# Layer 0's first pairs on x times weight and scale, GpSimd on one pair's shift sums and the first modulation job

## The chip, the cores and the metric

The kernel runs on one core of a Trainium2 chip, in one launch. A core has TensorE (PE in the profile), VectorE (DVE), ScalarE (ACT), GpSimd (POOL) and SyncE (SP, which here only issues DMAs), each with a program of its own; they wait for each other by semaphores. The metric is the time of the core on the device in microseconds, here the median of three runs.

## The reference

Two layers of a decoder. Each has a SwiGLU FFN, a mixer (retention beside sliding-window attention) and a second FFN, each on a normalised and modulated input:

```python
h = x * rsqrt(mean(x*x) + eps) * weight           # rmsnorm
h = h * (1 + scale) + shift                       # modulate
x = x + 0.5 * gate * ((silu(h @ Wg) * (h @ Wu)) @ Wd)
```

x has 512 tokens by 1024. Shift, scale and gate are nine vectors of 1024 a layer, `silu(c) @ w_ada + b_ada`, so they need 37.7 MB of weights a layer. The FFN's inner width is 2816, so 22 column tiles of gate and 22 of up. What the change uses is that the row factor and the shift can be taken out of the product: `h @ W = rstd * ((x * weight * (1 + scale)) @ W) + shift @ W`. The left product needs only the scale vector; rstd is one factor a token, and `shift @ W` one number a column (the "shift sums").

## The kernel before

Activations stand transposed, features on the 128 partitions, 8 tiles (KT) of 512 tokens. Every fp32 operand is split in a rounded high part and the remainder, and `product` makes three matmuls of 128x512 for one tile. A *unit* is one weight tile of 128 columns: 8 tiles, 24 matmuls. A *pair* is two units, of an FFN the gate and the up column. ScalarE makes a weight unit's high part (`split_weights`, L568) and VectorE the low part (L943); TensorE waits for `lo_ready`. A unit's weights come through the two `raw` buffers, so the load of a pair waits for the split of the pair before. In FFN, 11 up pairs make a half, then 4 pairs of `down` add to x; there are two halves. Behind each up pair VectorE and ScalarE evict it (SiLU, product, split again).

In every later stage the first two pairs run on x times weight and scale (`first_pairs`, `first_pair`, `deferred_pairs`), while the norm's factor is made; GpSimd makes the shift sums of both (`shift_products`, L489 to L497). In `norm_tile` VectorE multiplies a tile of x with the factor, ScalarE adds the shift and rounds (`norm_hi`, L625), VectorE makes the remainder (`norm_lo`, L1025).

Layer 0's first FFN is different: with `l < 1` all pairs run on the finished h. The start therefore is serial: 8 blocks of w_ada for the scale (`first_rows` on TensorE for some columns, `first_sum` on VectorE for the rest, L1273), the columns of scale and the gain (`first_columns`, L1292 to L1298, L1004), 8 blocks for the shift, its columns, then high and low parts of h (L785, L1336), then `pair_by_tile` with pair 0, in which TensorE takes tiles as they come.

The other modulation vectors come in *jobs* of 256 columns of w_ada, 28 own ones a layer and 8 for the next layer's first FFN. ScalarE issues the two loads of a job, VectorE makes eight multiply-adds (L953, L955), a transpose and a reduction (L965, L967), 5.3 us in all, behind an up pair or a down pair. TensorE *folds* a group of jobs with one matmul (`fold_jobs`, L1653), VectorE stores the result with the bias in `mod` (`ada_store`, L974). `GATE_JOBS` and `MIX_JOBS` say how many own jobs the first two folds cover; `fold_jobs` waits until the last of them is reduced. Each engine's order is written out by hand.

## Time and profile before

| | |
|---|---|
| median of three runs | 2506.55 us (2506.16 to 2508.14) |
| the profiled execution | 2506.7 us, of which the trace spans 2504.9 |
| TensorE busy | 2472.0 us (99%) |
| VectorE busy | 1501.5 us (60%) |
| ScalarE busy | 872.2 us (35%) |
| GpSimd busy | 210.3 us (8%) |
| DMA | 307.31 MB, mean 123 GB/s |

The busy time of an engine is the sum of its instructions' spans in the trace. Of the chain that ended last 94% is TensorE. What a change does to the time is so read from TensorE's timeline: where it waits, and for whom.

### The profile page before, as it was taken

The page shows a single profiled execution, that of the slowest core. Times are in us where ns is not written, and L with a number is a line of the kernel's source. Part 1 is how long each engine was busy: PE and PEld are TensorE (multiplying, and loading weights), DVE is VectorE, ACT ScalarE, POOL GpSimd, SP SyncE. Part 2 cuts the span into 40 slices and gives each one's busy share as a digit, 9 for nine tenths or more (in the row PEclk, how much of TensorE's full clock was granted, in tenths as well). Part 3 has the DMA queues.
Part 4 walks back from the last instruction along what each step waited for, and adds up shares of the span by engine and source line. Part 5 has one row for each costly group of instructions (what it writes and reads, how often), then busy time and mean ns, then how long its engine had stood idle before and what let it go on. Part 6 is the DMA issues. An engine that isn't in the chain of part 4 may idle for free.

```text
span 2504.9 us, 35621 instructions
## 1 busy us (share of the span) xinstructions
PE 2472.0 (99%) x11468; PEld 2012.8 (80%) x11468; DVE 1501.5 (60%) x2297; ACT 872.2 (35%) x1326; POOL 210.3 (8%) x151
## 2 busy tenths in 40 slices
PE   7999999999999999999999999999999999999998
PEld 5888888877788878888878888887777888788887
DVE  5677778677643477533467677877775435633332
ACT  3222333555423343222332223345553323331332
POOL 0013002000000040000140000210100002200001
PEclk9999999999999999999999999999999999999999
DMA  6665664222134336433336656532222343333332
GB/s 246 195 188 173 187 181 148 86 66 59 53 92 133 94 91 196 140 101 100 102 97 198 186 174 197 165 116 78 59 59 65 95 134 93 88 106 88 96 105 80
DMA packets 488916, 307.31 MB, mean 123 GB/s; under 512 B 9000, under 2 KB 480376, under 8 KB 488184
## 3 DMA queue, kind: packets, MB, share of 16 engines
q1 hardware_dynamic: 420816, 238.73, 32.2%
q10 hardware_dynamic: 68008, 67.48, 8.5%
q8 instruction: 41, 0.67, 0.1%
q14 instruction: 51, 0.42, 0.1%
HBM read 299.89 MB, written 6.29 MB: 122 GB/s over the span
## 4 chain that ended last, share of the span: by engine, by line
PE 94%; DVE 2%; issue 1%; ACT 1%; DMA 0%; DVEq 0%; SPq 0%; ACTq 0%
PE ps_proj L1600 28%; PE ps_proj L1602 28%; PE ps_proj L1601 28%; PE ps_mid L1870 1%; PE ps_mid L1766 1%; PE ps_o L1787 1%; PE ps_mid L1817 1%; PE ps_mid L1819 1%; PE ps_mid L1818 1%; PE ps_mid L1774 1%; PE ps_mid L1862 1%; DMA sb_scratch<-in_x 0%; DVE sb_scratch L1017 0%; PE ps_small L1593 0%; ACT sb_w_hi L568 0%
## 5 line engine op out<-in xcount | busy, mean ns | idle before, releaser
L1600 PE MATMUL ps_proj<-sb_a_hi,sb_w_hi 128*128 128x512 f32 x1908 | 745.5, 391 | 2.2 <-ACT sb_scratch L681 1.7
L1602 PE MATMUL ps_proj<-sb_a_hi,sb_w_lo 128*128 128x512 f32 x1908 | 742.8, 389 | 0.0
L1601 PE MATMUL ps_proj<-sb_a_lo,sb_w_hi 128*128 128x512 f32 x1908 | 742.8, 389 | 0.0
L568 ACT ACTIVATE sb_w_hi<-sb_raw 128x1024 fp32r<-128x1024 f32 (+1 forms) x388 | 430.9, 1110 | 849.1 <-PE ps_proj L1602 816.2
L943 DVE TENSOR_TENSOR sb_w_lo<-sb_raw,sb_w_hi 128x1024 fp32r<-128x1024 f32 (+1 forms) x388 | 514.1, 1325 | 323.2 <-ACT sb_w_hi L568 315.4
L1600 PE MATMUL ps_proj<-sb_h_hi,sb_w_hi 128*128 128x512 f32 x1212 | 480.1, 396 | 6.0 <-DVE sb_h_lo L1025 3.9
L1602 PE MATMUL ps_proj<-sb_h_hi,sb_w_lo 128*128 128x512 f32 x1212 | 472.4, 390 | 0.0
L1601 PE MATMUL ps_proj<-sb_h_lo,sb_w_hi 128*128 128x512 f32 x1212 | 472.2, 390 | 0.0
L1600 PEld LDWEIGHTS ps_proj<-sb_a_hi,sb_w_hi 128*128 128x128 f32 x1908 | 358.5, 188 | 78.7 <-ACT sb_scratch L681 3.0
L1602 PEld LDWEIGHTS ps_proj<-sb_a_hi,sb_w_lo 128*128 128x128 f32 x1908 | 358.4, 188 | 74.6
L1601 PEld LDWEIGHTS ps_proj<-sb_a_lo,sb_w_hi 128*128 128x128 f32 x1908 | 358.6, 188 | 74.3 <-issue 0.5
L1600 PEld LDWEIGHTS ps_proj<-sb_h_hi,sb_w_hi 128*128 128x128 f32 x1212 | 227.6, 188 | 66.4 <-issue 14.0
L1602 PEld LDWEIGHTS ps_proj<-sb_h_hi,sb_w_lo 128*128 128x128 f32 x1212 | 227.6, 188 | 48.5
L1601 PEld LDWEIGHTS ps_proj<-sb_h_lo,sb_w_hi 128*128 128x128 f32 x1212 | 227.7, 188 | 45.3
L955 DVE SCALAR_TENSOR_TENSOR sb_scratch<-sb_scratch,sb_c_act 128x256 f32<-128x256 f32 x448 | 223.7, 499 | 16.1
L471 POOL TENSOR_TENSOR sb_scratch<-sb_scratch 128x512 f32<-128x512 f32 x36 | 61.3, 1702 | 1567.1 <-ACT sb_scratch L579 1567.1
L1097 DVE SCALAR_TENSOR_TENSOR sb_x_or_values<-ps_proj,sb_half_gate,sb_x_or_values 128x512 f32 (+1 forms) x80 | 60.0, 750 | 198.5 <-PE ps_proj L1602 196.9
L1121 DVE TENSOR_TENSOR sb_scratch<-sb_scratch,ps_proj 128x512 f32<-128x512 f32 x82 | 56.4, 688 | 173.7 <-PE ps_proj L1602 173.5
L681 ACT ACTIVATE sb_scratch<-ps_proj 128x512 f32<-128x512 f32 x82 | 49.0, 598 | 303.8 <-PE ps_proj L1602 303.8
L752 ACT ACTIVATE sb_scratch<-sb_scratch,sb_small 128x256 f32<-128x256 f32 x128 | 63.1, 495 | 0.0
L1010 DVE SCALAR_TENSOR_TENSOR sb_h_lo<-sb_x_or_values,sb_gain,sb_h_hi (+1 forms) x40 | 58.7, 1467 | 5.6 <-ACT sb_h_hi L614 5.0
L1124 DVE TENSOR_TENSOR sb_a_lo<-sb_scratch,sb_a_hi 128x512 f32 (+1 forms) x82 | 56.1, 684 | 0.0
(210 smaller groups left out, 1824.6 us busy)
## 6 DMA issues: line engine op xcount, KB each, us to landing
sb_raw<-in_ffn_w_up SPq DMA_DIRECT2D x176, 512.0 KB, 3.8
sb_scratch<-in_w_ada ACTq DMA_DIRECT2D x128, 512.0 KB, 4.2
sb_raw<-in_w_in SPq DMA_DIRECT2D x100, 512.0 KB, 3.8
sb_raw<-in_ffn_w_down SPq DMA_DIRECT2D x64, 704.0 KB, 4.5
sb_raw<-in_w_branch_swa SPq DMA_DIRECT2D x16, 512.0 KB, 3.6
sb_raw<-in_w_branch_ret SPq DMA_DIRECT2D x16, 512.0 KB, 3.6
sb_raw<-in_w_out SPq DMA_DIRECT2D x16, 512.0 KB, 3.5
sb_scratch<-in_w_ada SPq DMA_DIRECT2D x10, 512.0 KB, 7.4
```

What stands on the lines that cost most here:

```text
L471: pool.tensor_tensor(square_sum, square_sum, squares[:, k % 2, :], ALU.add).then_inc(sq_used, 1)
L568: act.activation(Whi[s][:, 0:n], raw[s][:, 0:n], ACT.Copy).then_inc(hi_ready, 1)
L752: last = act.activation(p, p, ACT.Exp, bias=neg_m[w][:, n:n + 1], scale=HD ** -0.5, accum_out=row_sum[w][:, n:n + 1])
L943: dve.tensor_tensor(Wlo[s][:, 0:n], raw[s][:, 0:n], Whi[s][:, 0:n].bitcast(F), ALU.subtract).then_inc(lo_ready, 1)
L955: ins = dve.scalar_tensor_tensor(ada_acc, ada_raw[s][:, k % 4, :], col, ada_acc, ALU.mult, ALU.add)
L1010: dve.scalar_tensor_tensor(Hlo[:, k, :], XV[:, k, :], gain[:, bass.ds(k, 1)], Hhi[:, k, :].bitcast(F), ALU.mult, ALU.subtract).then_inc(gx ...
L1097: dve.scalar_tensor_tensor(XV[:, m, :], pA[s][:, :], half_gate[:, bass.ds(m, 1)], XV[:, m, :], ALU.mult, ALU.add).then_inc(bank_free[s], 1)
L1121: dve.tensor_tensor(work, side, pA[1][:, :], ALU.mult).then_inc(bank_free[1], 1)
L1124: dve.tensor_tensor(Alo[:, i, :], work, Ahi[:, i, :].bitcast(F), ALU.subtract).then_inc(act_lo, 1)
L1600: pe.matmul(bank, Whi[s][:, w], hi, start=first, stop=False)
L1601: pe.matmul(bank, Whi[s][:, w], lo, start=False, stop=False)
L1602: return pe.matmul(bank, Wlo[s][:, w], hi, start=False, stop=last)
```

## The change

In layer 0 too, pairs 0 and 1 now run on x times weight and scale. Pair 2 is the one taken tile by tile, with the finished h, and pairs 0 to 3 move out of the loop. The shift sums of pair 0 are made by TensorE (`kept_columns`, 16 matmuls of one column, with copies of the weights that SP loads a second time into `kept`), those of pair 1 by GpSimd, which then also makes the first job's multiply and add. Pair 0 is evicted behind the last tile of pair 2, then come the splits of pair 3, then pair 2's and pair 1's evictions; pair 1 has `side_1` and `work_1` of its own, and the three pairs have three pairs of PSUM banks. x is loaded in four parts and copied by ScalarE alone. The shift's 8 blocks are summed by VectorE in 1024 columns, none by TensorE. The jobs are shared out anew: 13 own ones before the second half instead of 14, the last own one and its fold in the second FFN instead of in the mix stage.

```diff
@@ -48,10 +48,9 @@
 LAYER_GATED = LAYER_PAIRS - UNGATED
 
 JOBS, FIRST_JOBS = 36, 8
-SCALE_PE, SHIFT_PE, FIRST_BUFS = 6, 4, 9
-ACT_COPIES, FIRST_AHEAD = (5, 6, 7), 3
-HALF_JOBS = (JOBS - FIRST_JOBS) // 2
-GATE_JOBS, MIX_JOBS = HALF - 2, HALF + 4
+SCALE_PE, FIRST_BUFS = 4, 9
+HALF_JOBS = HALF + KT // 2 - 2
+GATE_JOBS, MIX_JOBS = HALF - 3, HALF + 5
...
+                if n < TT:
+                    sp.dma_start(xtok[:, n, :], x[0, P * n:P * (n + 1), :]).then_inc(x_in[n], 16)
+                if n == KT - 1:
+                    load(0, 0, up_v[0][0, 0, 0])
+                first_block(n)
+                if n == KT - 1:
+                    load(0, 1, up_v[0][0, 1, 0])
+                if n == KT + TT - 1:
+                    for s in range(2):
+                        load(1, s, up_v[0][0, s, 1])
+            sp.wait_ge(xt_ps, 2 * TT)
+            sp.wait_ge(ssq_done, TT)
+            def keep(p):
+
+                for s in range(2):
+                    sp.dma_start(kept[p][s].rearrange("p (k c) -> p k c", c=P), up_v[0][0, s, p]).then_inc(kept_in[p][s], 16)
+
+            keep(0)
+            for s in range(2):
+                load(2, s, up_v[0][0, s, 2])
+            keep(1)
...
+            pool.wait_ge(first_mod, 1)
...
+            for s in range(2):
+                pool.wait_ge(kept_in[1][s], 16)
+                shift = mod[:, 0:KT].unsqueeze(2).broadcast_to([P, KT, P])
+                st.mark(pool.tensor_tensor(shift_tmp.rearrange("p (k c) -> p k c", c=P), kept[1][s].rearrange("p (k c) -> p k c", c=P), shift, ALU.mult))
+                st.wait()
+                for n in (UP_UNIT // 2, UP_UNIT // 4):
+                    st.mark(pool.tensor_tensor(shift_tmp[:, 0:n], shift_tmp[:, 0:n], shift_tmp[:, n:2 * n], ALU.add))
+                    st.wait()
+                pool.tensor_tensor(shift_acc[2 + s], shift_tmp[:, 0:P], shift_tmp[:, P:2 * P], ALU.add).then_inc(shift_made, 1)
+                pool.wait_ge(shift_made, 3 + s)
+            for s in range(2):
+                pool.wait_ge(ada_in[s], 16)
+            st.mark(pool.tensor_tensor(ada_both.rearrange("p (k c) -> p k c", c=256), ada_both.rearrange("p (k c) -> p k c", c=256),
+                                       c_act[:, :].unsqueeze(2).broadcast_to([P, KT, 256]), ALU.mult))
+            st.wait()
+            for n in (1024, 512):
+                st.mark(pool.tensor_tensor(ada_both[:, 0:n], ada_both[:, 0:n], ada_both[:, n:2 * n], ALU.add))
+                st.wait()
+            pool.tensor_tensor(ada_acc, ada_both[:, 0:256], ada_both[:, 256:512], ALU.add).then_inc(ada_used, 2)
...
-            act.wait_ge(gain_ready, 1)
             for k in range(KT):
-                act.wait_ge(xn_done, k + 1)
-                act.activation(xn[:, k, :], xn[:, k, :], ACT.Copy, scale=gain[:, k:k + 1]).then_inc(t_ready, 1)
-            for k in range(KT):
-                act.wait_ge(first_mod, 1 + k // (KT - SHIFT_PE))
-                act.wait_ge(t_ready, k + 1)
-                act.activation(normalised("ffn1", k)[0], xn[:, k, :], ACT.Identity, bias=mod[:, k:k + 1]).then_inc(split_hi, 1)
+                scaled_hi(0, k)
...
+                act.wait_ge(rb_ready, 1)
+                act.activation(rstd_row, pO[:, :], ACT.Copy).then_inc(row_ready, 1)
+                split_weights(2, 0, UP_UNIT)
+                act.wait_ge(first_mod, 1)
+                load_job(0, FIRST_JOBS)
+                hi(0, 1)
+                split_weights(2, 1, UP_UNIT)
+                hi(2, 3, 4, 5, 6, 7)
...
+            for k in range(KT):
+                if k == KT - 1:
+                    split_weights(0, 0, UP_UNIT)
+                    dve.wait_ge(cols_ps, 1)
+                    dve.tensor_copy(vcols[:, :], pS[:, 0:64 + 2 * MOD_TILES]).then_inc(cols_done, 1)
                 first_sum(k, scale_acc, first_raw[k][:, SCALE_PE * P:], scale_sum)
-            for k in range(KT - len(ACT_COPIES)):
-                dve.wait_ge(xt_ps, k + 1)
-                dve.tensor_copy(XV[:, k, :], pA[k % 2][:, :]).then_inc(xt_done, 1)
-            rstd_of(TT, 1.0 / D, ssq_done, TT, sums=ssq)
-            for k in range(FIRST_AHEAD, KT):
-                first_sum(k, scale_acc, first_raw[k][:, SCALE_PE * P:], scale_sum)
-                if k > FIRST_AHEAD:
-                    x_normed(k - FIRST_AHEAD - 1)
-            dve.wait_ge(cols_ps, 1)
-            dve.tensor_copy(vcols[:, :], pS[:, 0:64 + 2 * MOD_TILES]).then_inc(cols_done, 1)
...
             for k in range(KT):
-                first_sum(KT + k, shift_sum, first_raw[(KT + k) % FIRST_BUFS][:, 0:(KT - SHIFT_PE) * P], shift_sum_done)
-                if k < FIRST_AHEAD + 1:
-                    x_normed(KT - FIRST_AHEAD - 1 + k)
...
+                dve.wait_ge(gain_ready, 1)
+                scaled_lo(0, k)
+                if k == TT - 1:
+                    split_weights(0, 1, UP_UNIT)
...
+            shift_block(0)
+            shift_block(1)
+            split_weights(1, 0, UP_UNIT)
+            rstd_of(TT, 1.0 / D, ssq_done, TT, sums=ssq)
+            shift_block(2)
+            split_weights(1, 1, UP_UNIT)
+            for k in range(3, KT):
+                shift_block(k)
...
+                dve.wait_ge(row_ready, 1)
+                tile(0)
+                tile(1)
+                split_weights(2, 0, UP_UNIT)
+                dve.wait_ge(first_col, 1)
+                dve.tensor_tensor(mod[:, 0:KT], pS[:, 0:KT], vcols[:, 64:64 + KT], ALU.add).then_inc(first_mod, 1)
+                dve.wait_ge(first_mod, 1)
+                tile(2)
+                lo(0)
+                tile(3)
+                lo(1)
+                split_weights(2, 1, UP_UNIT)
+                tile(4)
+                lo(2)
+                tile(5)
+                lo(3)
+                tile(6)
+                lo(4)
+                tile(7)
+                lo(5)
+                lo(6)
+                lo(7)
+                gate(0)
+                value(0, 0)
+                split_weights(3, 0, UP_UNIT)
+                split_weights(3, 1, UP_UNIT)
+                rest(0, 0)
+                dve.wait_ge(unit_done, 2 * 2 + 4)
+                dve.wait_ge(bank_free[0], 3)
+                dve.wait_ge(act_lo, 2)
+                dve.tensor_tensor(work, side, pair_banks[2][1], ALU.mult).then_inc(bank_free[1], 1)
+                gate(1)
+                rest(2, 1)
+                value(1, 2)
+                rest(1, 2)
+                dve.sem_inc(ada_step, 6)
+                ada_turn_job(0, 0)
...
+                pe.wait_ge(xt_act, 2 * TT)
+                idle(pair_banks[1][0], 1)
+                pe.wait_ge(scale_sum, 1)
+                first_columns(pS[:, 240:240 + KT - SCALE_PE], KT - SCALE_PE, scale_acc).then_inc(scale_col, 1)
+                idle(pair_banks[1][0], 2)
+                for s in range(2):
+                    unit(0, 0, s, h_tile, waits={} if s else {k: (gx_lo, k + 1) for k in range(KT)})
+                unit(1, 1, 0, h_tile, bank=pair_banks[1][0], freed=0, after={SPREAD_AT: lambda: spread_rstd(0, pO, 0).then_inc(rb_ready, 1)})
+                def shift_columns():
+                    pe.wait_ge(shift_sum_done, 1)
+                    first_columns(pS[:, 0:KT], KT, shift_sum).then_inc(first_col, 1)
+
+                unit(1, 1, 1, h_tile, bank=pair_banks[1][1], freed=0, used=range(H_IN_A, KT - 1), after={KT - 2: shift_columns})
+                idle(pair_banks[2][0], 2)
+
+                def tile(k):
+                    return normalised("ffn1", k)
+
+                start_unit(2, 0, 0)
+                for k in range(KT + LAG):
+                    if k < KT:
+                        pe.wait_ge(split_lo, k + 1)
+                        last = product(pair_banks[2][0], 0, k, *tile(k), k == 0, k == KT - 1)
+                        if k == KT - 1:
+                            last.then_inc(unit_done, 1)
+                    if k == LAG:
+                        start_unit(2, 0, 1)
+                    if k >= LAG:
+                        last = product(pair_banks[2][1], 1, k - LAG, *tile(k - LAG), k == LAG, k == KT + LAG - 1)
+                    if 1 <= k <= 4:
+                        sums = kept_columns((k - 1) // 2, 4 * ((k - 1) % 2), 4 * ((k - 1) % 2) + 4)
+                        if k == 4:
+                            sums.then_inc(shift_ps, 1)
+                last.then_inc(unit_done, 1)
+                unit(3, 3, 0, tile, freed=1, after={1: kept_sums})
+                unit(3, 3, 1, tile, freed=1)
...
-                        job = (lambda l, i: load_next_layers_job(l, i - 2)) if f else (lambda l, i: load_job(l, q0 + i - 1))
-                        up(2, UP_UNIT, job, False)
+                                up(2, UP_UNIT, lambda l, i: load_job(l, q0), False)
+                        job = (lambda l, i: load_next_layers_job(l, i - 3)) if f else (lambda l, i: load_job(l, q0 + i - 2))
+                        if f:
+                            up(2, UP_UNIT, lambda l, i: load_job(l, JOBS - 1), False)
...
-                rest = FIRST_JOBS + GATE_JOBS + MIX_JOBS
-                ada_store(fold_no(l, REST_FOLD), rest, JOBS - rest, MOD_TILES * l + 2 * rest)
...
-                        down(0, fold_next if f else (lambda: fold_jobs(fold_no(l, GATE_FOLD), job_no(l, FIRST_JOBS + mixed), 0, mixed)))
+                        if f:
+                            fold_jobs(fold_no(l, REST_FOLD), job_no(l, JOBS), rest, JOBS - FIRST_JOBS - rest)
+                        down(0, (lambda: None) if f else (lambda: fold_jobs(fold_no(l, GATE_FOLD), job_no(l, FIRST_JOBS + mixed), 0, mixed)))
                         with pe.Fori(1, KT // 2) as j:
                             down(j)
+                        if f:
+                            fold_next()
...
```

## Rows read from the trace of the kernel before

**Rows 1.** The page's busy times by engine, share of span, instructions.
```profile
PE 2472.0 (99%) x11468; PEld 2012.8 (80%) x11468; DVE 1501.5 (60%) x2297; ACT 872.2 (35%) x1326; POOL 210.3 (8%) x151
```

**Rows 2.** TensorE's timeline: start, duration, line, tiles, count, idle before.
```profile
25.77 2.74 PE L1561 MATMUL ps_mid<-sb_scratch,sb_c_act 128*128 128x512 f32 x8
28.35 0.50 PE L1666 MATMUL ps_proj<-sb_consts,sb_pos_i 128*128 128x1 f32 x4
...
45.34 1.42 PE L1600 MATMUL ps_proj<-sb_a_hi,sb_w_hi 128*128 128x512 f32 x1
...
80.27 0.39 PE L1600 MATMUL ps_proj<-sb_a_hi,sb_w_hi 128*128 128x512 f32 x1
...
1267.92 0.49 PE L1600 MATMUL ps_proj<-sb_h_hi,sb_w_hi 128*128 128x512 f32 x1 [1.94 <-issue]
```

**Rows 3.** Busy by engine in a window, then clock, DMA share, GB/s.
```profile
44.00:48.00 4.00, 4.00 (x8) 2.17 (x7) 4.00 (x7) 3.94 (x7) 0.00 (x0) 0.50 0.61 218
```

**Rows 4.** DMA rate in 40 slices of 0 to 44 us.
```profile
GB/s 0 48 162 282 418 413 404 305 306 248 410 428 421 417 417 413 410 410 368 304 290 308 380 410 406 413 417 395 413 417 384 130 22 0 0 0 0 156 279 458
```

**Rows 5.** ScalarE's timeline, one square of x's row.
```profile
18.28 1.04 ACT L772 ACTIVATE sb_h_hi<-sb_scratch 128x1024 fp32r<-128x1024 f32 x1
```

**Rows 6.** VectorE's timeline at the start.
```profile
28.62 0.96 DVE L1292 TENSOR_TENSOR sb_scratch<-ps_mid,sb_consts 128x768 f32<-128x768 f32 x1 [0.91 <-PE ps_mid L1561]
...
30.87 0.17 DVE L1004 SCALAR_TENSOR_TENSOR sb_gain<-sb_mod,sb_vector_cols 128x8 f32<-128x8 f32 x1
...
36.39 1.22 DVE L943 TENSOR_TENSOR sb_w_lo<-sb_raw,sb_w_hi 128x1024 fp32r<-128x1024 f32 x1
```

**Rows 7.** GpSimd's timeline in layer 0's second FFN and after it.
```profile
907.80 1.90 POOL L489 TENSOR_TENSOR sb_scratch<-sb_raw,sb_mod 128x1024 f32<-128x1024 f32 x1 [1.96 <-DVE sb_small L992]
...
913.91 2.10 POOL L489 TENSOR_TENSOR sb_scratch<-sb_raw,sb_mod 128x1024 f32<-128x1024 f32 x1 [0.20 <-POOL sb_scratch L497]
916.18 1.51 POOL L494 TENSOR_TENSOR sb_scratch<-sb_scratch 128x512 f32<-128x512 f32 x1 [0.18 <-POOL sb_scratch L489]
...
1263.81 1.28 POOL L494 TENSOR_TENSOR sb_scratch<-sb_scratch 128x512 f32<-128x512 f32 x1 [0.18 <-POOL sb_scratch L489]
1265.27 0.73 POOL L494 TENSOR_TENSOR sb_scratch<-sb_scratch 128x256 f32<-128x256 f32 x1 [0.18 <-POOL sb_scratch L494]
1266.18 0.46 POOL L497 TENSOR_TENSOR sb_scratch<-sb_scratch 128x128 f32<-128x128 f32 x1 [0.18 <-POOL sb_scratch L494]
```

**Rows 8.** VectorE's timeline in layer 0's second FFN.
```profile
910.70 1.40 DVE L1017 SCALAR_TENSOR_TENSOR sb_scratch<-ps_o,sb_gain,sb_x_or_values 128x512 f32<-128x512 f32 x2
...
914.17 2.38 DVE L1025 SCALAR_TENSOR_TENSOR sb_a_lo<-sb_scratch,sb_mod,sb_a_hi 128x512 fp32r<-128x512 f32 x1
916.48 2.30 DVE L943 TENSOR_TENSOR sb_w_lo<-sb_raw,sb_w_hi 128x1024 fp32r<-128x1024 f32 x1
...
926.32 0.75 DVE L1025 SCALAR_TENSOR_TENSOR sb_a_lo<-sb_scratch,sb_mod,sb_a_hi 128x512 fp32r<-128x512 f32 x1
926.98 0.75 DVE L1017 SCALAR_TENSOR_TENSOR sb_scratch<-sb_scratch,sb_gain,sb_x_or_values 128x512 f32<-128x512 f32 x1
...
934.80 0.15 DVE L1031 COPY sb_small<-ps_mid 128x2 f32<-128x2 f32 x1
```

**Rows 9.** ScalarE's timeline in the same place.
```profile
937.85 0.63 ACT L645 ACTIVATE sb_a_hi<-sb_scratch 128x512 fp32r<-128x512 f32 x1 [1.55 <-DVE sb_scratch L1049]
```

**Rows 10.** TensorE's timeline at the mix fold and in the mix stage.
```profile
355.04 0.38 PE L1653 MATMUL ps_mid<-sb_scratch,sb_consts 128*128 128x120 f32 x2
...
424.27 0.50 PE L1817 MATMUL ps_mid<-sb_w_hi,sb_h_hi 128*128 128x512 f32 x1 [0.99 <-DVE sb_h_lo L1025]
```

**Rows 11.** VectorE's timeline in the same two places.
```profile
355.82 0.42 DVE L967 TENSOR_REDUCE sb_scratch<-sb_scratch 128x8 f32<-128x256 f32 x1
...
422.09 0.68 DVE L974 TENSOR_TENSOR sb_mod<-ps_mid,sb_vector_cols 32x8 f32<-32x8 f32 x4
```

**Rows 12.** Instruction groups by form: count, busy time, mean ns, idle before.
```profile
L1010 DVE SCALAR_TENSOR_TENSOR sb_h_lo<-sb_x_or_values,sb_gain,sb_h_hi x24 | 37.0, 1540 | 2.7 <-ACT sb_h_hi L614 2.1
```

More of the change, by code:

```diff
@@ L376, in ffn_loads @@
                     up(0, b0, True)
-                if half == 0:
+                if f and half == 0:
                     for p in range(2):
@@ L1201, in ffn @@
                         if f == 0:
-                            own_job(HALF - 1 + half + j)
+                            own_job(first_own + j)
                     down(KT // 2 - 1, UP_UNIT)
                     if f == 0 and half == 0:
-                        own_job(HALF + KT // 2 - 2)
+                        own_job(first_own + KT // 2 - 1)
+                    if f and half == 0:
+                        with dve.If(l < DEPTH - 1):
+                            ada_store(fold_no(l, NEXT_FOLD), 0, FIRST_JOBS, nc.s_assert_within(
+                                MOD_TILES * (l + 1), MOD_TILES, MOD_TILES * (DEPTH - 1),
+                                skip_runtime_bounds_check_because="the last layer does not come here"))
             def rope(no, side_no, ps, cos, sin, outs, s=None):
@@ L1333, in _, with shift_block @@
[L1333 to L1336 removed]
+                dve.wait_ge(gain_ready, 1)
+                scaled_lo(0, k)
+                if k == TT - 1:
+                    split_weights(0, 1, UP_UNIT)
+            def shift_block(k):
+                first_sum(KT + k, shift_sum, first_raw[(KT + k) % FIRST_BUFS], shift_sum_done)
@@ L1681, in _, with kept_columns @@
-            for k in range(KT):
-                first_rows(KT + k, ((pM[:, 1, :], SHIFT_PE * P, (KT - SHIFT_PE) * P),))
-            idle(1)
-            pe.wait_ge(shift_sum_done, 1)
-            first_columns(pA[1], KT - SHIFT_PE, shift_sum).then_inc(first_col, 1)
-            idle(2)
+                    pe.matmul(bank, ident, XV[:, 0, :], start=True, stop=True)
+            def kept_columns(s, first, end):
+                if first == 0:
+                    pe.wait_ge(kept_in[0][s], 16)
+                for k in range(first, end):
+                    last = pe.matmul(first_sums[0][:, s:s + 1], kept[0][s][:, P * k:P * (k + 1)], mod[:, k:k + 1], start=(k == 0), stop=(k == KT - 1))
+                return last
@@ new lines, in kept_sums, with first_layers_pairs, tile @@
+            def kept_sums():
+                pe.wait_ge(row_ready, 1)
+                pe.wait_ge(shift_made, 4)
+                for s in range(2):
+                    last = pe.matmul(first_sums[1][:, s:s + 1], shift_acc[2 + s], ones, start=True, stop=True)
+                last.then_inc(shift_ps, 1)
+            def first_layers_pairs():
+                pe.wait_ge(xt_act, 2 * TT)
[3 more added lines that the diff above has]
+                idle(pair_banks[1][0], 2)
+                for s in range(2):
+                    unit(0, 0, s, h_tile, waits={} if s else {k: (gx_lo, k + 1) for k in range(KT)})
[5 more added lines that the diff above has]
+                idle(pair_banks[2][0], 2)
+                def tile(k):
+                    return normalised("ffn1", k)
[17 more added lines that the diff above has]
+                unit(3, 3, 1, tile, freed=1)
@@ L1727, in ffn @@
                                 deferred_pairs()
-                            with pe.If(l < 1):
-                                pair_by_tile()
-                                for p in range(1, 3):
-                                    for s in range(2):
-                                        unit(b0 + p, g0 + p, s, tile)
-                    with pe.Fori(0 if half else 3, HALF) as i:
+                    with pe.Fori(0 if half else 3 if f else 4, HALF) as i:
                         for s in range(2):
```

255 lines of the change are left out of this document (125 added, 130 removed).

## The prediction, made before the result

> **What bounds the kernel now.** I read the busy times first: TensorE is busy 2472 of 2504.9 us, VectorE 1501, GpSimd 210 [rows 1]. So time can be won or lost only where TensorE stands still or does something other than products. I then read TensorE's timeline from the start. Its first product of layer 0 starts at 45.34 us and runs at first with 1.42 us for one product, and pair 3 (the fourth pair) starts at 80.27 us [rows 2]. From there to the last microseconds the timeline has only short holes (the longest is the 1.94 us at 1267.92). One product costs 0.227 us, a unit of 24 products 5.44 us, a pair 10.9 us: from 45.34 to 80.27 are three pairs, 32.6 us, and the slow start [rows 2]. At 44 to 48 us the granted clock is 0.50, which is 1.2 GHz, after a stretch with waits [rows 3]. The question is therefore where pair 3 starts after the change, and what the later edits add.
>
> **Part 1: when the first products start.** The eighth scale block needs four x rows of 0.52 MB, eight blocks of 0.52 MB, one weight unit of 0.52 MB and 0.5 MB of small transfers, 7.3 MB. The first 20 slices of 1.1 us of the DMA row add up to 7.57 MB [rows 4], so it lands at about 22.0 us, and the weight unit one transfer earlier. ScalarE copies x, squares it in four steps of 1.04 us to about 20.8, and splits the first weight unit, an instruction as wide as a square [rows 5]: 21.9. VectorE's share of that split is 1.14 (1.22 less the overlap with the next [rows 6]), the column copy about 0.4 (an estimate), the last scale step as long as the 512 columns of rows 8, 0.75: 24.2. From the scale columns to the gain it was 2.42 us with 768 columns (28.62 to 31.04) [rows 6]; with 512 I take 1.9: 26.1. ScalarE's high part (0.7) and VectorE's low part (0.75) follow; first product at 27.7, against 45.3. TensorE's own share is smaller, since two passes of 512 columns take 0.87 us instead of 1.37 for 768 (8 instructions, two blocks, 2.74) [rows 2].
>
> The first unit goes at VectorE's pace, 0.66 us a tile plus one split of 1.14: the last low part at about 33.5, the unit's end at 34.3. The second unit ends at 39.7, the third with the spread of the norm (512 fp32 columns, 0.9 by the rate above) at 46.1. The fourth has eight one-column sums behind its seventh tile; two of them took 0.50 at 28.35, with their tail [rows 2], so eight about 1.6: they end at 52.6, the unit at 53.2. Is VectorE in time for them? It runs eight shift blocks of 1024 columns, at about 1.3 us each (no row of that size; the nearest is 1.22 for a subtraction of 1024 [rows 6]), two splits and twelve small steps; the second split waits for the second unit (39.7 + 1.3 + 1.2 = 42.2), five blocks follow with 1.38 each: 49.1, so 2 us early. The shift columns, hence the modulation, are ready at about 53.0.
>
> So four of the six units before pair 3 are done at 53.2, when the kernel before had been at products for 8 us. If VectorE had pair 2's tiles ready in time, pair 3 would start between 65 and 71. That is the gain of the change.
>
> **Part 2: GpSimd against VectorE.** At 53.0 both start: GpSimd twelve tensor_tensor instructions, all SBUF to SBUF (products and three sums for each half of pair 1, then the first job), and VectorE the eight normalised tiles of pair 2. In the layer's second FFN the trace shows these two together. While GpSimd's product runs from 913.91 to 916.01, VectorE's low part, 0.75 alone (at 926.32) [rows 8], takes 2.38 us, 914.17 to 916.55; the split after it takes 2.30 instead of 1.22 under the next GpSimd sum, and that sum itself 1.51 instead of 1.28 [rows 7, 8]. Each ends one own duration after the other's end: they take turns, one instruction each, even where VectorE has several in a row. VectorE's tiles that read PSUM are not slowed (1.40 for two at 910.70) [rows 8].
>
> The Trainium skill, "SBUF — State Buffer", section "Who interferes with whom", says this as a rule: a VectorE instruction with two SBUF inputs and a GpSimd instruction that reads SBUF exclude each other, and the loser "fully blocks". The trace agrees with it (2.38 us for 0.75). By this rule the last low part comes at the 80.5 us worked out below; read as a mere slowdown by the mean stretch, the trace gives the first rival.
>
> In the new code a tile's product reads the SBUF row, not PSUM, so all 14 tile instructions from tile 2 on and one split are of the blocked kind: 14 x 0.66 + 1.14 = 10.4 us [pitch in rows 8]. GpSimd alone: 1.90 + 1.28 + 0.73 + 0.46 = 4.37 per half [rows 7], 8.7 for both; the job's product is twice as wide, 3.8, its first sum 2.56, then 1.28 and 0.73: 8.4; in all 17.1. In turns, VectorE has 15 instructions and GpSimd 12, so GpSimd's are all done before VectorE's last: low part 7 at 53.0 + 10.4 + 17.1 = 80.5. (Bounds: about 65 if nothing is blocked, 53.0 + 10.4 and 1.6 for ScalarE's first high part; 82.5 with 0.1 us at each handover.) The low parts come at about 56, 60, 66, 68, 76, 79, 80, 80.5: the job's 3.8 us product stands between 3 and 4. TensorE's pair by tile starves in holes of up to 6 us, and I expect clock 0.5 there as in rows 3, but its end (80.5 and five groups of three products, 84) is not last.
>
> Behind low part 7 stands pair 0's eviction and only then split 3: in the second FFN the same chain from the copy of the shift columns at 934.80 to the end of ScalarE's high part at 938.48 is 3.7 us [rows 8, 9], and the two splits add 1.04 + 1.22 and a handover of 0.1: 6.1 in all. Pair 3 starts at 86.6, against 80.27: +6.3. Two sums of pair 1 inside pair 3's first unit add 0.4.
>
> **Part 3: the later edits.** The mix fold now needs 24 own jobs with 13 instead of 14 in the first half, so the last is the one behind the last pair of the half. In this trace that job's reduction ends at 356.24, and the fold ran at 355.04 [rows 10, 11]; it must wait, 1.2 us, in both layers: +2.5. The rest fold leaves the mix stage: VectorE loses four stores, 422.09 to 422.77, which stand before the low part for which TensorE waited 0.99 us [rows 10, 11]: -0.65 a layer, -1.3. The fold itself (0.3 us) only moves. In the second FFN's last up pair of layer 0 VectorE now has a job and stores before its first add: by rows 11 it is done some 10 us after that pair, and the bank is next needed after 15: nothing. The SP queue's new kept loads (two before, two behind the loads of pair 2, the last held by the split of pair 1 at 42.2) are 2 MB, 5 us at the 410 GB/s of rows 4, and land by about 48, before GpSimd's 53.0; tables and pair 3's weights follow by 60: nothing. The angle tables' buffer, a landing place now, is written only after the first half's up pairs: nothing. The two DMA issues that ScalarE does before its first high part cost 0.8 us under GpSimd's first product: nothing.
>
> **Sum.** +6.3 + 0.4 + 2.5 - 1.3 = +7.9 us on the profiled execution's 2506.7: 2514.6. The median of the three runs is 2506.55, the same for this purpose. Own range from the handovers, a start 1 to 2 us earlier or later, and a cold first unit: 2510 to 2519.
>
> **Rivals.**
> 1. *The block is a share, not turns.* VectorE's low parts of the weight-scaled x have a mean of 1.54 us over 24 [rows 12], against 0.75 alone, factor 2.05. The 9.1 us of tiles after the first low part (56) become 18.7: last low part at 74.7, pair 3 at 80.8, in all +0.5 + 0.4 + 1.2: about 2509. For it: a mean is what survives when instructions drift apart. Against: each row of 7 and 8 fits turns.
> 2. *Faster: the norm chain isn't last.* If VectorE's tiles get through in bursts, because GpSimd's instructions start late or lose the turn, low part 7 is done at about 65, pair 3 starts at 71.1, -9.2 + 1.6: about 2499. The point is low part 7 before 72.6 us (80.27 less 6.1 and 1.6): from there on the change wins. For it: 18 us of earlier products are certain. Against: rows 7 and 8.
> 3. *The early phase slips.* A clock at 0.5 through the first unit costs 24 x 0.2 = 5 us less what VectorE's pace hides, some 2 to 3: 2517. The same if the eighth block lands late.
>
> **Chances.** Turns with my numbers, rival 3 in it, 0.66; rival 1 0.14; rival 2 0.20. No change means within 0.2%, 5 us. Of the first case a tenth ends within 5 us, so slower 0.60, same 0.18, faster 0.22. The range is 2499 to 2519: it leaves out half of rival 2 and a little above.
>
> **What would show it.** First product near 28 us; TensorE's fourth unit ended near 53; GpSimd busy without a break from 53 to about 79; low parts with 2 to 4 us each between 53 and 80, granted clock 0.5 in part of that; pair 3 near 86.6; TensorE waiting about 1.2 us at the mix fold twice; the 0.99 us wait of the mix stage at about 0.35. The prediction is wrong if low parts stay near 0.75 us under GpSimd, or if pair 3 starts before 80.

## The result, and the profile after

The changed kernel takes 2516.1 us (median of ten runs, 2513.1 to 2521.3 without the one below), the kernel before 2506.5 in the same comparison: ratio 1.0034, interval 1.0026 to 1.0042. It is slower by 0.34%; the prediction was 2514.6. In a second comparison, with a profile of 2514.4 us span (2516.2 executed), the ratio was 1.0042 (1.0026 to 1.0059). All rows of after are from that second profile: the first was of an execution that kept the clock at 0.75 throughout and took 3103 us.

In what follows "pair 3 at 87.35" means that its first product starts there, and "low part 7" is the low part of the last of pair 2's eight tiles.

TensorE's timeline of after (start, duration, line, tiles, count, idle before and its releaser):

```profile
30.23 1.41 PE L1723 MATMUL ps_proj<-sb_h_hi,sb_w_hi 128*128 128x512 f32 x1
...
53.30 1.84 PE L1788 MATMUL ps_small<-sb_consts,sb_scratch 128*128 128x1 f32 x16
...
61.31 0.50 PE L1723 MATMUL ps_mid<-sb_a_hi,sb_w_hi 128*128 128x512 f32 x1 [1.80 <-DVE sb_a_lo L1107]
...
66.68 0.80 PE L1723 MATMUL ps_mid<-sb_a_hi,sb_w_hi 128*128 128x512 f32 x1 [2.97 <-DVE sb_a_lo L1107]
...
87.35 0.41 PE L1723 MATMUL ps_proj<-sb_a_hi,sb_w_hi 128*128 128x512 f32 x1
...
364.01 0.49 PE L1775 MATMUL ps_mid<-sb_ada_part,sb_consts 128*128 128x128 f32 x2 [1.10 <-DVE sb_ada_part L1049]
...
432.34 0.50 PE L1967 MATMUL ps_mid<-sb_w_hi,sb_h_hi 128*128 128x512 f32 x1 [0.27 <-DVE sb_h_lo L1107]
```

Products begin 15.1 us earlier than before (45.34, [rows 2]), yet pair 3 starts at 87.35 against 80.27. When the fourth unit ends, at 55.8 us, 13.6 us of the lead are left: the kernel before has done four units 10.9 us ahead of its pair 3, at 69.4. These 13.6 us and 7.1 us more are lost between 56 and 87 us. The fold at 364.01 now waits; the wait of the mix stage, 0.99 before [rows 10], is 0.27.

The two engines that fight, first VectorE, then GpSimd, in the same stretch of after:

```profile
66.66 1.10 DVE L1099 SCALAR_TENSOR_TENSOR sb_scratch<-sb_scratch,sb_gain,sb_x_or_values 128x512 f32<-128x512 f32 x1
67.68 0.94 DVE L1107 SCALAR_TENSOR_TENSOR sb_a_lo<-sb_scratch,sb_mod,sb_a_hi 128x512 fp32r<-128x512 f32 x1
68.66 3.97 DVE L1099 SCALAR_TENSOR_TENSOR sb_scratch<-sb_scratch,sb_gain,sb_x_or_values 128x512 f32<-128x512 f32 x1
72.56 2.83 DVE L1107 SCALAR_TENSOR_TENSOR sb_a_lo<-sb_scratch,sb_mod,sb_a_hi 128x512 fp32r<-128x512 f32 x1
75.43 1.65 DVE L1099 SCALAR_TENSOR_TENSOR sb_scratch<-sb_scratch,sb_gain,sb_x_or_values 128x512 f32<-128x512 f32 x1
77.00 2.54 DVE L1107 SCALAR_TENSOR_TENSOR sb_h_lo<-sb_scratch,sb_mod,sb_h_hi 128x512 fp32r<-128x512 f32 x3
79.91 0.16 DVE L1406 COPY sb_small<-ps_small 128x2 f32<-128x2 f32 x1 [0.37 <-PE ps_small L1801]
```

```profile
66.25 0.96 POOL L493 TENSOR_TENSOR sb_scratch<-sb_scratch 128x256 f32<-128x256 f32 x1 [0.18 <-POOL sb_scratch L493]
67.39 0.69 POOL L496 TENSOR_TENSOR sb_scratch<-sb_scratch 128x128 f32<-128x128 f32 x1 [0.18 <-POOL sb_scratch L493]
68.45 3.64 POOL L502 TENSOR_TENSOR sb_scratch<-sb_scratch,sb_c_act 128x2048 f32<-128x2048 f32 x1 [0.37 <-POOL sb_scratch L496]
72.27 2.58 POOL L507 TENSOR_TENSOR sb_scratch<-sb_scratch 128x1024 f32<-128x1024 f32 x1 [0.18 <-POOL sb_scratch L502]
75.02 1.50 POOL L507 TENSOR_TENSOR sb_scratch<-sb_scratch 128x512 f32<-128x512 f32 x1 [0.18 <-POOL sb_scratch L507]
76.70 0.96 POOL L510 TENSOR_TENSOR sb_scratch<-sb_scratch 128x256 f32<-128x256 f32 x1 [0.18 <-POOL sb_scratch L507]
```

Read them as one list. GpSimd's product ends at 72.09, VectorE's tile, 0.75 alone [rows 8], at 72.63; GpSimd's sum ends at 74.85, the low part at 75.39; 76.52 and 77.08. Each VectorE instruction ends 0.54 to 0.56 us after the GpSimd instruction beside it, and between two VectorE instructions GpSimd has its turn. That is what "turns" means below.

The windows of after (length, TensorE busy, count, granted clock, DMA share, GB/s):

```profile
20.00:30.00 10.00, 8.04 (x21) 0.73 1.08 367
60.00:65.00 5.00, 2.40 (x11) 0.72 0.58 183
65.00:70.00 5.00, 3.32 (x12) 0.50 0.20 59
75.00:80.00 5.00, 4.55 (x15) 0.50 0.00 0
80.00:85.00 5.00, 5.00 (x17) 0.73 0.00 0
```

Starved of tiles, TensorE is granted 1.2 GHz from about 62 to 82 us, and works off the backlog of pair 2 at that speed.

### The profile page after: what moved, and what is told of

It is laid out like the page before. It is cut to its first block, busy times and chain, and to the rows that moved or that the text cites. A ratio compares the mean times of both kernels' runs of the same rounds, so it can differ in the third digit from the quotient of the medians.

```text
span 3101.2 us, 35641 instructions
## 1 busy us (share of the span) xinstructions
PE 3076.6 (99%) x11488; PEld 2155.6 (70%) x11488; DVE 1511.7 (49%) x2295; ACT 876.1 (28%) x1332; POOL 226.4 (7%) x163
## 4 chain that ended last, share of the span: by engine, by line
PE 98%; DVE 1%; DMA 0%; ACT 0%; SPq 0%; issue 0%; ACTq 0%; DVEq 0%
PE ps_proj L1723 28%; PE ps_proj L1725 28%; PE ps_proj L1724 28%; PE ps_mid L2020 1%; PE ps_mid L1920 1%; PE ps_mid L1969 1%; PE ps_mid L1967 1%; PE ps_mid L1968 1%; PE ps_o L1941 1%; PE ps_mid L1928 1%; PE ps_mid L1723 1%; PE ps_mid L2012 1%; PE ps_mid L1725 1%; PE ps_mid L1724 1%; DMA sb_raw<-in_ffn_w_up 0%; PE ps_small L1716 0%
## 5 line engine op out<-in xcount | busy, mean ns | idle before, releaser
L1723 PE MATMUL ps_proj<-sb_a_hi,sb_w_hi 128*128 128x512 f32 x1878 | 859.7, 458 | 0.5 <-issue 0.5
L1724 PE MATMUL ps_proj<-sb_a_lo,sb_w_hi 128*128 128x512 f32 x1878 | 858.4, 457 | 0.0
L1725 PE MATMUL ps_proj<-sb_a_hi,sb_w_lo 128*128 128x512 f32 x1878 | 858.2, 457 | 0.0
L1723 PE MATMUL ps_proj<-sb_h_hi,sb_w_hi 128*128 128x512 f32 x1210 | 557.7, 461 | 1.1 <-issue 1.0
L1725 PE MATMUL ps_proj<-sb_h_hi,sb_w_lo 128*128 128x512 f32 x1210 | 554.2, 458 | 0.0
L1724 PE MATMUL ps_proj<-sb_h_lo,sb_w_hi 128*128 128x512 f32 x1210 | 550.0, 455 | 0.0
L1723 PEld LDWEIGHTS ps_proj<-sb_a_hi,sb_w_hi 128*128 128x128 f32 x1878 | 375.7, 200 | 157.5 <-issue 1.1
L1724 PEld LDWEIGHTS ps_proj<-sb_a_lo,sb_w_hi 128*128 128x128 f32 x1878 | 375.2, 200 | 156.3
L1092 DVE SCALAR_TENSOR_TENSOR sb_h_lo<-sb_x_or_values,sb_gain,sb_h_hi 128x512 fp32r<-128x512 f32 (+1 forms) x48 | 62.9, 1322 | 5.8 <-ACT sb_h_hi L662 5.7
L788 ACT ACTIVATE sb_scratch<-ps_proj 32x512 f32<-32x512 f32 (+1 forms) x48 | 28.3, 590 | 131.7 <-PE ps_proj L1725 131.4
```

What stands on the lines that cost most here:

```text
L1092: dve.scalar_tensor_tensor(Hlo[:, k, :], XV[:, k, :], gain[:, bass.ds(k, 1)], Hhi[:, k, :].bitcast(F), ALU.mult, ALU.subtract).then_inc(gx ...
L1723: pe.matmul(bank, Whi[s][:, w], hi, start=first, stop=False)
L1724: pe.matmul(bank, Whi[s][:, w], lo, start=False, stop=False)
L1725: return pe.matmul(bank, Wlo[s][:, w], hi, start=False, stop=last)
```

## The experiments

In rows of an experiment the line numbers are its own; its edit is against the changed kernel.

**The changed kernel again.** 

> The changed kernel unchanged, for a trace of it at the full clock. Turn-taking theory (GpSimd and VectorE alternate, one instruction each): first product near 28 us, the fourth unit ended near 53, GpSimd busy from 53 to about 79, the last low part of pair 2 near 80.5, pair 3 near 86.6, two waits of about 1.2 us at the mix fold, whole time 2514 to 2517 us. Share theory (every low part about twice as long): last low part near 75, pair 3 near 81, and the rest of the loss, 5 us or more, would have to lie in later stages.

 2517.8 us. Last low part 79.54, pair 3 87.35, GpSimd at work from 55.69 to 77.66, two fold waits of 1.10 us. The turns fit this, and a mere share does not.

**GpSimd's work left out.**

```diff
-st.mark(pool.tensor_tensor(shift_tmp..., kept[1][s]..., shift, ALU.mult))   # and three sums, for each half
+pool.memset(shift_acc[2 + s], 0.0).then_inc(shift_made, 1)
-st.mark(pool.tensor_tensor(ada_both..., c_act..., ALU.mult))                # and three sums
+pool.memset(ada_acc, 0.0).then_inc(ada_used, 2)
```

> Leaves out what GpSimd computes before the first angle tables: its 12 tensor_tensor are gone, three memsets of 128, 128 and 256 columns stand in their place, so pair 1's shift sums and the first job's column sums are zeros. Turn-taking theory: last low part of pair 2 at 53.0 + 10.4 + 1.6 = 65, pair 3 at 71 to 72, that is 15 us earlier than with the 12 instructions, whole time 15 us less: about 2501. Rival (the early part costs little and the loss lies in the later edits, the folds and stores): 2 to 6 us less, about 2511 to 2514. It would also show that without GpSimd's work the change is faster than the kernel before by about 5 us.

 2503.5 us, ratio to before 0.9989 (0.9977 to 1.0001): 14.3 us less than the changed kernel. Pair 1's sums and the first job's are zeros here. Low parts take 0.75 us (the last three 2.07 together), the last is done at 66.4, and pair 3 starts here:

```profile
64.35 2.07 DVE L1091 SCALAR_TENSOR_TENSOR sb_h_lo<-sb_scratch,sb_mod,sb_h_hi 128x512 fp32r<-128x512 f32 x3
```
```profile
73.21 0.44 PE L1707 MATMUL ps_proj<-sb_a_hi,sb_w_hi 128*128 128x512 f32 x1
```

From the modulation vector, done at 54.30, to low part 7 it is 12.1 us; in the changed kernel it is 24.2 (55.34 to 79.54). So 12 instructions on an engine that is busy 9% of the time cost VectorE's chain 12.1 us and the whole kernel 14.3; part of the difference is TensorE's clock, which stays at 1.00 in this profile. Rival 2's point (low part 7 before 72.6) was on the right side: pair 3 comes 7.1 us before the old 80.27. Against the kernel before, the interval of the whole time just includes no difference.

**The job behind the last low part.**

```diff
+pool.wait_ge(split_lo, KT)
 for s in range(2):
     pool.wait_ge(ada_in[s], 16)
```

> GpSimd starts the first job only when the last low part of pair 2 is done; pair 1's sums stay where they are. Turn-taking theory: only the 8.7 us of the two halves stand against VectorE, last low part at 53.0 + 10.4 + 8.7 = 72, pair 3 near 78, 8.4 us earlier, whole time about 2508. Share theory: the number of low parts that meet GpSimd falls by a third or so; last low part earlier by 3 to 4 us, about 2512. Rival against both: the job moves behind into the splits and evictions of pairs 0 to 2 and blocks them instead (8.4 us of GpSimd against splits of 1.0 to 1.2 us), pair 3 then earlier by only 0 to 3 us.

 2516.7 us, ratio 1.0037 (1.0024 to 1.0050): next to nothing gained on the changed kernel. Its VectorE and TensorE rows, and one window:

```profile
69.72 2.07 DVE L1109 SCALAR_TENSOR_TENSOR sb_h_lo<-sb_scratch,sb_mod,sb_h_hi 128x512 fp32r<-128x512 f32 x3
...
77.34 0.16 DVE L1408 COPY sb_small<-ps_small 128x2 f32<-128x2 f32 x1 [5.55 <-PE ps_small L1803]
```
```profile
85.02 0.41 PE L1725 MATMUL ps_proj<-sb_a_hi,sb_w_hi 128*128 128x512 f32 x1
```
```profile
70.00:75.00 5.00, 5.00 (x17) 0.50 0.00 0
```

The low part came when the turns said (71.79, expected 72), and pair 3 did not follow (85.0, expected 78). VectorE waits 5.55 us for pair 0's column sums, because TensorE, without a hole from 70 us on, was still at half clock. The rival had the small gain right (0 to 3 us), but for it the job among the splits was the reason; the runs with fillers below separate the two. The half clock I had not expected: the turns have a second cost, and it outlasts them.

**Fillers against the clock.** Products into an unused bank ahead of the tiles for which TensorE waits:

```diff
 if k < KT:
+    if k in {1: 4, 2: 7, 4: 8}:      # warm; job_later_warm {1: 4, 2: 7}
+        pe.wait_ge(row_ready, 1)     # the halves: {1: 2, 2: 4, 4: 4} and {1: 2, 2: 4}
+        idle(pO[:, :], count[k])
     pe.wait_ge(split_lo, k + 1)
```

> The changed kernel, with 19 products into an unused bank (512 fp32 columns, 0.47 us each) in the holes in which TensorE waits for tiles 1, 2 and 4 of pair 2. In the changed kernel the granted clock was 0.50 from 62 to 81 us, pair 2's last product ended at 87.4 and the two last splits of pair 3 each waited for a unit of pair 2. If the chain behind the last low part (79.5 us, then 6.1 us of eviction and splits) alone sets pair 3's start: clock back at 1.0, pair 2 done by 83, pair 3 at 85.7 instead of 87.35, 1.7 us less. If the products at half clock are what is late and hold more than that, 2 to 4 us less. If fillers don't keep the clock: no change or 1 us more.

 

> GpSimd's first job behind the last low part as in the run job_later (low part at 71.8 us, yet pair 3 only at 85.0, and the clock at 0.50 from 61 to 81), with 11 filling products before tiles 1 and 2. Clock theory (what kept pair 3 back there were TensorE's products and column sums at half speed): clock 1.0 throughout, pair 2 done near 78, pair 3 near 79, 6 us earlier than in job_later, whole time near 2510. Rival (the job, now beside the evictions and splits, holds pair 3 whatever the clock): pair 3 within 2 us of 85.

 A filler is two records of 0.45 us, so I had put in twice what I meant; the two kernels took 2519.3 (ratio 1.0047) and 2512.4 us (1.0016), with pair 3 at 89.2 and 83.0. The clock was 1.00 in every window from 55 to 95 us, but TensorE itself came late. Then half of them:

> The run warm put in too much: a filling product took 0.90 us, not 0.47, so its 19 products filled 17.0 us where the holes had 7 or so, and TensorE itself became late by some 4 us (pair 0's sums ready at 83.0 instead of 79.6, pair 3 at 89.2). Here 10 products, 9.0 us, stand in the same places. If the chain behind the last low part alone sets pair 3: 79.5 + 6.1 = 85.6 us, 1.7 less than the changed kernel's 87.35. If TensorE at half clock still held more: up to 3 us less. If the fillers' price eats the clock's gain: 87 to 88.

 

> As job_later_warm (pair 3 at 83.0; its fillers ran until 70.1 where tile 2 was ready at 66), with 6 filling products instead of 11, 5.4 us. Clock theory: TensorE is at tile 2 by 66.5, pair 0's sums done near 72.7 and the last product of pair 2 near 79, pair 3 near 79.3, 6 us before job_later at half clock (85.0), whole time near 2509. Rival (the job beside the evictions holds it): no earlier than 82.

 Pair 3's first product, first behind the unmoved job, then behind the job moved back:

```profile
85.22 0.50 PE L1723 MATMUL ps_proj<-sb_a_hi,sb_w_hi 128*128 128x512 f32 x1 [0.77 <-DVE sb_w_lo L1021]
```
```profile
81.00 0.50 PE L1725 MATMUL ps_proj<-sb_a_hi,sb_w_hi 128*128 128x512 f32 x1 [1.10 <-DVE sb_w_lo L1023]
```

The early phase of each execution is shifted a little, so count from the start of the instruction that makes the modulation vector (55.2 in the changed kernel, 54.9 with fillers): pair 3 comes 32.2 us behind it in the changed kernel and 30.3 with fillers. The last low part is then done at 79.3 and pair 3 follows 5.9 us later, which is the chain behind it (6.1 expected); 1.9 us were the half clock's. With the job moved back it is 30.9 us without and 25.6 with fillers: there the clock was worth 5.3 us, and what is left goes with the job, which now stands beside the splits (VectorE's two splits of pair 3 take 3.93 us together, where they take 2.4 alone). The whole time follows in the second case (2511.6, ratio 1.0014, against 2516.7) but not in the first: 2520.3 (1.0043, four executions), although pair 3 is earlier. The profile of the first, an execution of 2526.7 where the other three took 2519.5 to 2520.7, has holes where a loop and where layer 1 begin:

```profile
99.06 0.79 PE L1723 MATMUL ps_proj<-sb_a_hi,sb_w_hi 128*128 128x512 f32 x1 [2.17 <-issue]
...
1281.07 0.79 PE L1723 MATMUL ps_proj<-sb_h_hi,sb_w_hi 128*128 128x512 f32 x1 [4.98 <-issue]
```

In the changed kernel these are 0 and 1.67 us. "issue" is time for which the profile shows no releaser; 5.5 us more of it, and half clock behind it, account for the long profiled execution. They are not shown to come from the fillers: with nearly twice as many (the run above with pair 3 at 89.2) the loop begins without such a hole and layer 1 with this one,

```profile
1278.28 0.49 PE L1723 MATMUL ps_proj<-sb_h_hi,sb_w_hi 128*128 128x512 f32 x1 [1.75 <-issue]
```

and the next experiment, which has no fillers, has one of 1.82 us at the loop. Why the other three executions took about 2520 us is open.

**The tiles from PSUM.**

```diff
-norm_tile(0, "ffn1", k, 0)       # all tiles read the SBUF copy of the norm's row
+norm_tile(0, "ffn1", k, KT)      # all read it in PSUM
```

> All eight normalised tiles of pair 2 read the norm's row from PSUM instead of its SBUF copy, so the eight tile instructions have one SBUF input less; nothing else changes. Turn-taking that holds for two SBUF inputs alone: the tiles (8 x 0.66 = 5.3 us) run beside GpSimd, last low part 4 to 6 us earlier, near 75, whole time about 2511. Rival (GpSimd's instruction blocks VectorE whatever it reads): no change within 1 us. Second rival (tiles from PSUM are no longer blocked, but the low parts are, and they stand one for one against GpSimd's all the same): 0 to 2 us earlier.

 2513.3 us, ratio 1.0022 (1.0012 to 1.0032), pair 3 at 81.8. VectorE, GpSimd's product beside the last low parts, and TensorE where the loop begins:

```profile
63.48 0.75 DVE L1099 SCALAR_TENSOR_TENSOR sb_scratch<-ps_o,sb_gain,sb_x_or_values 128x512 f32<-128x512 f32 x1
64.15 0.98 DVE L1107 SCALAR_TENSOR_TENSOR sb_a_lo<-sb_scratch,sb_mod,sb_a_hi 128x512 fp32r<-128x512 f32 x1
65.16 0.75 DVE L1099 SCALAR_TENSOR_TENSOR sb_scratch<-ps_o,sb_gain,sb_x_or_values 128x512 f32<-128x512 f32 x1
...
67.28 8.62 DVE L1107 SCALAR_TENSOR_TENSOR sb_h_lo<-sb_scratch,sb_mod,sb_h_hi 128x512 fp32r<-128x512 f32 x3
```
```profile
67.26 3.60 POOL L502 TENSOR_TENSOR sb_scratch<-sb_scratch,sb_c_act 128x2048 f32<-128x2048 f32 x1 [0.37 <-POOL sb_scratch L496]
```
```profile
96.88 0.49 PE L1723 MATMUL ps_proj<-sb_a_hi,sb_w_hi 128*128 128x512 f32 x1 [1.82 <-issue]
```

Every tile takes 0.75 us beside a busy GpSimd, and only the low parts and the split are held; the last three low parts, back to back, take 8.62 us against GpSimd's 3.60, 2.61 and 1.52. The last is done at 75.9 (near 75 expected). The block depends on the second SBUF input. The Trainium skill says so too ("SBUF — State Buffer", "Who interferes with whom": a VectorE instruction with at most one SBUF input, outside the modes in which it uses both its ports, does not contend with GpSimd), and the trace agrees: 0.75 us for each of these tiles.

**The mix fold three tiles later.**

```diff
-down(0, lambda: fold_jobs(fold_no(l, MIX_FOLD), ...))        # between the two units
+down(0, inside={2: lambda: fold_jobs(fold_no(l, MIX_FOLD), ...)})   # behind tile 2 of the second
```

> The changed kernel with the mix fold three tiles further on, inside the second unit of the first down pair. Its wait of 1.10 us at 364.01 and at 1590.87 us goes, in both layers: 2.2 us less than the changed kernel. Rival: the fold's readers on VectorE (the stores and the gain of the mix stage) are then late and the wait comes back behind it: 0 to 1 us less.

 2513.7 us, ratio 1.0019 (1.0010 to 1.0029). TensorE's timeline has no wait at the fold in either layer, and no wait for VectorE or ScalarE came in its place: 2.2 us by the timeline. The whole time can't confirm the size, since its ratio is 0.0015 to 0.0023 below those of the changed kernel, 4 to 6 us, and in this profile pair 3 is 1.1 us later (88.42).

**GpSimd relieved altogether.**

```diff
-pool...                                    # both the shift sums and the job
-last = pe.matmul(first_sums[1]..., shift_acc[2 + s], ones)
+last = kept_columns(s, 0, KT, 1)           # 16 one-column products
-ada_turn_job(0, 0)
+ada_sum_job(0, FIRST_JOBS, 0)
```

> GpSimd does nothing before the angle tables: pair 1's two shift sums are 16 one-column products on TensorE inside pair 3's first unit (as pair 0's already are), and VectorE makes the first job behind pair 1's eviction, in eight steps. Everything is computed. Pair 3 at 73.2 as in the run no_pool; the 16 columns take 1.9 us instead of 0.5, +1.4; the job's eight steps (about 4 us) lie on VectorE beside pair 3 and may delay its eviction by up to 1 us. Whole time 1.4 to 2.5 us above no_pool's 2503.5: about 2505, 1 to 2 us below the kernel before. If the job's steps are not hidden: 2508.

 2509.5 us, ratio 1.0011 (1.0001 to 1.0020): 4 us above what I expected, a miss. Pair 3 started at 73.4, but the 16 products took 4.3 us in two groups, not 1.9 (each is two records of 0.115 us at full clock), the second slower than the first, and the clock fell between 77 and 78 us, within the second group:

```profile
76.52 2.77 PE L1772 MATMUL ps_o<-sb_mod,sb_angle_tables 128*128 128x1 f32 x16
```
```profile
80.00:85.00 5.00, 5.00 (x14) 0.58 0.00 0
```

TensorE had no idle time there. It had just run one-column products, and was at 1.2 GHz for the 5 us behind them. Pair 0's, in groups between full products, had no such effect in the run without GpSimd's work. The same 16 products in four groups between tiles, in the last experiment below, ran at full clock:

```profile
80.00:85.00 5.00, 5.00 (x39) 1.00 0.70 207
```

**Two attempts at a better version.** Both also have the mix fold three tiles later, as above. First GpSimd's sums behind the last low part, used in pair 3's second unit, the job on VectorE:

```diff
+pool.wait_ge(split_lo, KT)                 # before the shift sums; the job goes to VectorE
-unit(3, 3, 0, tile, freed=1, after={1: kept_sums})
+unit(3, 3, 1, tile, freed=1, after={1: kept_sums})
```

> Everything is computed. GpSimd makes pair 1's two sums only behind the last low part of pair 2 (from about 66.5 us, 8 instructions, 8.7 us and the blocking), they are summed up by TensorE inside the second unit of pair 3 instead of the first, VectorE makes the first job behind pair 1's eviction, and the mix fold stands three tiles later. Expected: low parts at 0.75 us each, the last at 66.5; clock 1.0 throughout; pair 3 at 73.3 plus what GpSimd takes from one shift-and-gate product and the first split of VectorE there, 0 to 3 us; mix fold without its two waits of 1.10: about 2502 to 2505, against 2507.2 of the kernel before, ratio 0.998 to 0.999. If the turns only move (from the low parts to the splits): pair 3 near 77 or later, no gain against before.

 2513.1 us, ratio 1.0021 (1.0012 to 1.0029); pair 3 at 80.9 instead of 73.3 to 76. Two things went wrong. VectorE stood behind the late sums (3.37 us) and then made the job before the splits of pair 4:

```profile
100.28 0.79 PE L1710 MATMUL ps_proj<-sb_a_hi,sb_w_hi 128*128 128x512 f32 x1 [7.78 <-DVE sb_w_lo L1009]
```

And the clock fell with no more idle time than in the run without GpSimd's work: TensorE's holes in pair 2 are 0.37, 0.43 and 0.71 us in both. An early window and a late one there, then here:

```profile
26.00:28.00 2.00, 2.00 (x8) 1.00 1.02 408
...
60.00:65.00 5.00, 4.29 (x28) 1.00 0.55 165
```
```profile
26.00:28.00 2.00, 2.00 (x10) 0.50 1.02 408
...
60.00:65.00 5.00, 4.29 (x23) 0.75 0.80 252
65.00:70.00 5.00, 5.00 (x16) 0.50 0.00 2
```

The executions differ before that stretch: here TensorE ran its fillers ahead of the first product at half clock, and everything up to the modulation vector came 1.4 us later.

Then the sums as one-column products in four groups between tiles, and the job in three pieces in VectorE's holes:

```diff
+unit(3, 3, 0, tile, freed=1, after={n: (lambda n=n: kept_sums(n)) for n in range(4)})   # 4 columns each
 ...
 value(0, 0)
+ada_sum_job(0, FIRST_JOBS, 0, 0, 3)
 split_weights(3, 0, UP_UNIT)
+ada_sum_job(0, FIRST_JOBS, 0, 3, 6)
 ...
+ada_sum_job(0, FIRST_JOBS, 0, 6, KT)    # before pair 2's eviction
```

> Everything is computed. GpSimd does nothing before the angle tables. Pair 1's sums are 16 one-column products on TensorE, in four groups between tiles of pair 3's first unit (in the run no_gpsimd they stood in one block, 4.4 us, after which the clock was 0.50 for 6 us). VectorE makes the first job in three pieces in stretches in which it was idle there (3, 3 and 2 steps of 0.5 us, in holes of 1.7, 1.5 and 2.0 us). The mix fold stands three tiles later. Expected: pair 3 at 73.3, clock 1.0; the groups 3.8 us instead of 0.4; no waits at the mix fold: no_pool's 2503.5 + 3.4 - 2.2 = 2504.7, ratio to before about 0.999. If the clock falls before 65 us as it did in sums_later_fold with the same rows up to there, pair 3 at 80 and 2510 or more; if the pieces of the job don't fit the holes, pair 3 1 us later.

 2507.5 us, ratio 1.0001 (0.9991 to 1.0011): no difference to the kernel before. Pair 3 at 79.05 in its profile, with the clock at 0.50 from 62 to 70 although the tiles came in time. Its eleven executions fall apart by their mean clock: four at 0.998 or 0.999 took 2502.8 to 2504.7, seven at 0.993 to 0.997 took 2507.2 to 2516.1. The forecast 2504.7 holds for the four. That the fall in pair 2 separates the two groups is inferred from the mean clocks; one execution was profiled. No version that computes everything is faster than the kernel before by more than the measurement can tell.

## Why the prediction was right

- *First product near 28, fourth unit ended near 53.* 30.23 and 55.8, 2.5 us late. The gain came at 28.0 instead of 26.1. The weight unit came at 22.1, where ScalarE was to start its split at 20.8, so VectorE's split and the last scale step behind it ended 1.2 us later, and the step from columns to gain took 2.6 us instead of 1.9. The eighth block came at 23.5, not 22.0; 0.2 us of this is a slip in the sum, for the first 20 slices of rows 4 add up to 7.24 MB, the first 21 to 7.56. In that profile TensorE's own fillers then ran at half clock until 30.2 (window 20 to 30, clock 0.73); in the runs that had full clock there the first product came at 29.1.
- *Turns, low part 7 at 80.5.* 79.54, from a modulation 2.3 us later: 24.2 us instead of 27.5. The sum counted every GpSimd microsecond as blocking, 17.1 beside VectorE's own 10.4. Without GpSimd's work the stretch takes 12.1, so the 12 instructions cost 12.1 us and not 17.1. Two overlaps show in the rows: at 57.13 VectorE waited 1.01 us for ScalarE, while GpSimd went on, and in each turn VectorE's instruction ends 0.54 us behind GpSimd's where it has 0.75 of its own. How the 5 us divide between them is not shown. The mechanism is shown by three runs: without GpSimd's instructions the last low part came at 66.4, with 8 of the 12 at 71.8, with tiles that need one SBUF input at 75.9.
- *Low part 7, then 6.1 us, pair 3 at 86.6.* 87.35. The chain held (5.9 us with the clock kept), but at half clock TensorE itself was last: the first split of pair 3 waited for pair 2's first unit until 84.9, and pair 2's last product ended where pair 3 began. I had put that end at 84 and called it not last. By the chain alone pair 3 would have come at 85.6, so this cost 1.7 us, 1.9 by the run with fillers. In the job_later run the same neglect cost 5 to 7 us. It did not hurt the forecast only because both chains ended within 2 us of each other. So that pair 3 was only 0.75 us off is in part luck: a modulation 2.3 us late and TensorE 1.7 us late stand against turns that were counted 3.3 us too long.
- *Pair 3: +6.3.* +7.1. *Pair 1's sums: +0.4.* 0.36 us between the products' starts (88.76 to 89.12).
- *Mix fold: +2.5.* 1.10 twice, +2.2, shown by moving the fold. *Rest fold out of the mix stage: -1.3.* The wait went from 0.99 to 0.27 in layer 0 and likewise in layer 1: -1.4.
- Sum: +7.1 + 0.4 + 2.2 - 1.4 = +8.3, where the spans differ by 9.5. The remaining 1.2 us come in small steps in both layers: the delay against before is 8.1 us at 685.54 and 8.4 at 936.86, 9.0 at 1912.46 and 9.3 at 2163.78. Of each of these two steps 0.12 is a wait for a low part (0.24 before, 0.36 after); the others I can't assign. The larger waits beside it stand in both kernels.
- Rival 1 (a share, 2509) fell: low parts take 0.94 to 2.83 us by what GpSimd runs beside them, not twice their own. Rival 2 (faster, 2499) is nearly what the kernel without GpSimd's work does, 2503.5 with pair 3 at 73.2 instead of 71.1. Rival 3 (early phase slips) happened in part, +2.5, and was made up for by the shorter turns.

## What to carry to other kernels

A bulk instruction put on an idle GpSimd is not free when VectorE works from SBUF to SBUF at the same time: count most of its duration into VectorE's chain, one instruction of the one for one of the other (12.1 us here, where GpSimd's instructions were counted with 17.1), and look which of VectorE's operands could be in PSUM. Then ask what starved TensorE does to its own clock: a chain that is not last at 2.4 GHz may be last at 1.2, and moving the blocking work away may give next to nothing until the clock is kept (2516.7 against 2517.8 us here, and 5 less with fillers). A window in which TensorE is neither full nor idle has to be measured in many executions.
